# Rows of an output product: the gate row multiplied in at the copy out of PSUM, one VectorE operation for scale and residual

### Which function is being tuned?

```python
def rmsnorm(x, g):
    x32 = x.astype(jnp.float32)
    y = x32 * lax.rsqrt(jnp.mean(x32 * x32, axis=-1, keepdims=True) + EPS)
    return (y * g.astype(jnp.float32)).astype(x.dtype)

def mlstm_readout(h, o, norm_g, w_out):
    ...
    return y @ w_out

# second_block
    yx, yc = mlstm_mixer(hx, hc, m_in_w[j], m_in_b[j], m_norm_g[j], m_out_w[j], ctx_out)
    x = x + g1[..., None, :] * rmsnorm(yx, post_mix_g[i])
    hx = modulate(rmsnorm(x, pre_ffn_g[i]), sh2, sc2)
    yx = conv_ffn(hx, ffn_up_w[i], ffn_conv_w[i], ffn_conv_b[i], ffn_down_w[i], True)
    x = x + g2[..., None, :] * rmsnorm(yx, post_ffn_g[i])
```

### What does the change do?

VectorE makes the gate row before the first block instead of before the last. The copy out of PSUM becomes a multiplication by the gate row's columns, and the statistics are taken from PSUM instead of from the copy. Squared mean plus variance becomes one operation, and epsilon moves into ScalarE's root as its bias. Scaling by the reciprocal and adding the residual become one VectorE operation, which waits for the reloaded rows; GpSimd's eight additions there are gone. The last addition of the kernel, after the feed-forward part, stays on GpSimd.

```diff
             for t in range(NT):
-                tile_root(4, t)
+                act.wait_ge(s("st_v0"), NT * 4 + t + 1)
+                act.activation(sdv[:, t:t + 1], ve[:, t:t + 1], ACT.Sqrt, bias=eps_col).then_inc(s("st_s0"), 1)
                 if t >= 2:
                     new_rows(t - 2)
...
             def copy_out(j, t):
                 n, at = TT["mout"] + 8 * j + t, slice(HALF * j, HALF * j + HALF)
                 dve.wait_ge(t_ready, n + 1)
-                dve.tensor_copy(Q[:, t, at], PS[:, 4 + n % 4, 0:HALF]).then_inc(t_free, 1)
-                dve.wait_ge(t_free, n + 1)
-                mark(dve.bn_stats(st[:, 4 * t + j, :], Q[:, t, at]))
+                mark(dve.bn_stats(st[:, 4 * t + j, :], PS[:, 4 + n % 4, 0:HALF]))
+                dve.tensor_tensor(Q[:, t, at], PS[:, 4 + n % 4, 0:HALF], ROW[:, 0, at], ALU.mult).then_inc(t_free, 1)
 
             def branch_stats(t):
                 settled()
                 mark(dve.bn_aggr(mv[:, t, :], stf[:, 24 * t:24 * t + 24]))
                 settled()
-                mark(dve.tensor_tensor(ve[:, t:t + 1], mv[:, t, 0:1], mv[:, t, 0:1], ALU.mult))
-                settled()
-                dve.scalar_tensor_tensor(ve[:, t:t + 1], ve[:, t:t + 1], RMS_EPS, mv[:, t, 1:2], ALU.add, ALU.add).then_inc(s("st_v0"), 1)
+                dve.tensor_scalar(ve[:, t:t + 1], mv[:, t, 0:1], mv[:, t, 0:1], mv[:, t, 1:2], ALU.mult, ALU.add).then_inc(s("st_v0"), 1)
+
+            def add_gated(t):
+                tile_rstd(4, t)
+                dve.wait_ge(t_free, TT["mout"] + 24 + t + 1)
+                dve.scalar_tensor_tensor(XR[:, t, :], Q[:, t, :], rs[:, t:t + 1], XR[:, t, :], ALU.mult, ALU.add).then_inc(s("x_new"), 1)
...
+            gate_row(80)
             for j in range(3):
                 for t in range(NT):
                     copy_out(j, t)
-            gate_row(80)
+            dve.wait_ge(s("x_back"), 32)
             for t in range(NT):
                 copy_out(3, t)
                 branch_stats(t)
-                branch_scale(4, t)
+                add_gated(t)
                 if t >= 3:
                     new_rstd(t - 3)
...
-            def add_branch(i, tiles):
+            def add_branch():
 
-                for t in tiles:
-                    pool.wait_ge(s("b_norm"), NT * i + t + 1)
+                for t in range(NT):
+                    pool.wait_ge(s("b_norm"), t + 1)
                     pool.tensor_tensor(XR[:, t, :], XR[:, t, :], Q[:, t, :], ALU.add).then_inc(s("x_new"), 1)
...
-            pool.wait_ge(s("x_back"), 32)
             pool.memset(eps_col, RMS_EPS).then_inc(s("eps_ok"), 1)
...
-            add_branch(0, range(NT))
...
-            add_branch(1, range(NT))
+            add_branch()
```

### What does the profiler show before the change?

One profiled execution on the slowest core, in us unless ns is written; L12 is line 12 of the kernel. 1 busy time (PEld: TensorE's weight loads), 2 busy tenths in 40 slices (PEclk: granted clock), 3 DMA queues, 4 the chain that ended last, 5 costly groups with the idle time before them and its releaser, 6 DMA issues.

```text
span 3618.5 us, 37082 instructions
## 1 busy us (share of the span) xinstructions
PE 3262.2 (90%) x14921; PEld 2431.7 (67%) x14942; DVE 1458.7 (40%) x2577; ACT 885.6 (24%) x1549; POOL 724.9 (20%) x307
## 2 busy tenths in 40 slices
PE   4995888888689997999999989999997799999997
PEld 2452345555676896888888864447877778888886
DVE  3007699986342236222222263113463632222226
ACT  2012344445312212111111132102342422112211
POOL 2000000000421113333333330001111423223223
PEclk9997789899799998999999999999998899999999
DMA  6101210011212111111111131100003121211112
GB/s 150 44 24 58 82 36 24 24 36 35 59 59 99 36 37 41 47 47 58 46 46 46 47 137 47 47 26 6 22 1 123 36 64 47 58 47 46 46 47 93
DMA packets 173177, 187.53 MB, mean 52 GB/s; under 512 B 24267, under 2 KB 137803, under 8 KB 172668
## 3 DMA queue, kind: packets, MB, share of 16 engines
q1 hardware_dynamic: 163840, 173.00, 15.2%
q10 hardware_dynamic: 9212, 12.79, 1.1%
HBM read 172.09 MB, written 13.68 MB: 51 GB/s over the span
## 4 chain that ended last, share of the span: by engine, by line
PE 62%; issue 16%; DVE 11%; POOL 6%; ACT 3%; DMA 1%; POOLq 0%; ACTq 0%; SPq 0%; DVEq 0%
PE psum L631 9%; PE psum L632 9%; PE psum L633 9%; PE psum L624 7%; PE psum L614 6%; POOL weights_parts L2354 3%; PE psum L1024 3%; PE psum L744 3%; DVE x_cols L1746 2%; POOL region L2406 2%; DVE rows L1744 2%; PE psum L785 2%; PE psum L1044 2%; PE psum L738 2%; DVE x_rows L1691 1%
## 5 line engine op out<-in xcount | busy, mean ns | idle before, releaser
L2354 POOL TENSOR_TENSOR weights_parts<-weights,weights_parts 128x2048 fp32r<-128x2048 f32 (+1 forms) x81 | 372.5, 4599 | 916.2 <-ACT weights_parts L1183 916.2
L631 PE MATMUL psum<-x_cols_parts,weights_parts 128*128 128x512 f32 x1344 | 525.4, 391 | 13.4 <-POOL weights_parts L2354 11.0
L633 PE MATMUL psum<-x_cols_parts,weights_parts 128*128 128x512 f32 x1344 | 524.6, 390 | 0.0
L633 PE MATMUL psum<-weights_parts,region_parts 128*128 128x512 f32 (+1 forms) x1120 | 409.6, 366 | 0.0
L631 PE MATMUL psum<-weights_parts,region_parts 128*128 128x512 f32 x864 | 337.6, 391 | 6.8 <-DVE region_parts L2308 5.8
L632 PE MATMUL psum<-weights_parts,region_parts 128*128 128x512 f32 x864 | 337.1, 390 | 0.0
L631 PEld LDWEIGHTS psum<-x_cols_parts,weights_parts 128*128 128x128 f32 x1344 | 253.5, 189 | 67.2 <-issue 12.6
L633 PEld LDWEIGHTS psum<-x_cols_parts,weights_parts 128*128 128x128 f32 x1344 | 253.4, 189 | 52.8
L1183 ACT ACTIVATE weights_parts<-weights 128x2048 fp32r<-128x2048 f32 (+1 forms) x81 | 153.2, 1891 | 467.1 <-DMA region<-in_bup_h_dram 142.4
L631 PE MATMUL psum<-weights_parts,x_cols_parts 128*128 128x256 f32 x768 | 220.3, 287 | 28.4 <-POOL wide_parts L2384 12.2
L633 PEld LDWEIGHTS psum<-weights_parts,region_parts 128*128 128x128 f32 x1120 | 211.9, 189 | 33.9
(11 more groups left out here) (323 smaller groups left out, 5188.4 us busy)
## 6 DMA issues: line engine op xcount, KB each, us to landing
weights<-in_ada_w_dram SPq DMA_DIRECT2D x24, 1024.0 KB, 5.2
weights<-in_ffn_up_w_dram SPq DMA_DIRECT2D x42, 512.0 KB, 4.7
weights<-in_w_up_dram SPq DMA_DIRECT2D x16, 1024.0 KB, 5.0
weights<-in_w_down_dram SPq DMA_DIRECT2D x16, 1024.0 KB, 5.1
weights<-in_m_in_w_dram SPq DMA_DIRECT2D x7, 2048.0 KB, 7.8
weights<-in_ffn_down_w_dram SPq DMA_DIRECT2D x10, 1024.0 KB, 5.1
weights<-in_xa_wkv_dram SPq DMA_DIRECT2D x4, 2048.0 KB, 8.1
weights<-in_w_in_dram SPq DMA_DIRECT2D x3, 2048.0 KB, 17.8
```

The lines of the kernel that those rows point to most:

```text
L631: pe.matmul(o, lhsT=a_hi, rhs=b_hi, start=(first and i == 0), stop=False)
L633: m = pe.matmul(o, lhsT=a_lo, rhs=b_hi, start=False, stop=(last and i == len(terms) - 1))
L2354: pool.tensor_tensor(WLO[buf][:, 0:width], WRAW[buf][:, 0:width], WHI[buf][:, 0:width], ALU.subtract).then_inc(s("w_lo"), 1)
```

### How fast was the old version?

| what | value |
|---|---|
| time, median of 3 runs | 3622.05 us (3621.49 to 3622.98) |
| profiled execution, its own time | 3620.31 us |
| its span | 3618.5 us |
| busy share: TensorE, VectorE, ScalarE, GpSimd | 90%, 40%, 24%, 20% |
| 2812.5 to 2840.0 us: TensorE busy | 27.32 of 27.50 us |
| 2840.0 to 2858.0 us: TensorE busy | 3.60 of 18.00 us, granted clock 0.57 |
| 2840.0 to 2858.0 us: VectorE, ScalarE, GpSimd busy | 15.85, 11.16, 9.83 us |
| 2747.40 to 2766.45 us: GpSimd busy | one weight subtraction, 4.62 us |
| third block: copies start at | 2811.06, 2813.94 and 2816.82 us |

### What did the forecast say?

TensorE was taken to set the pace until the last block, where VectorE's chain of waits does. Savings of 8.4 us over seven steps and 1.8 at the first tile, together 10.2, gave 3611.8 us, 8 times in 10 between 3608.0 and 3615.5.

### Did it help?

About level: a run takes 0.33% less time than it did.

The changed kernel takes 3609.30 us (median of 20 runs, 3606.49 to 3618.86), the kernel before 3622.73 us in the same comparison (3619.92 to 3627.10). The ratio is 0.9967, 95% interval 0.9961 to 0.9974: faster by 0.33%. Single executions spread more than that: in the five of the changed kernel above 3614 us the granted clock of TensorE averaged 0.945 to 0.947, in the other fifteen (3606.49 to 3612.62 us) 0.949 to 0.952.

The account below looks back on a forecast made before the run.

Parts of the forecast that it names:

- The mechanism: Last block: the one-element multiplication on VectorE, 1.25 us, ends with GpSimd's addition, so that addition holds VectorE in every tile.
- The hold: Last block, each tile: VectorE's wait for GpSimd's addition, taken as 1.25 us, to go when that addition is removed.
- The pace: Time per tile in the last block: from 4.41 us to 3.21, saving 8.4 us over seven steps.
- 0.05 for ScalarE: Last block, each tile: 0.05 us added for the root's bias and the queue on ScalarE.
- The first tile: Last block: GpSimd's weight subtraction, no longer competing with the gate row, lets the first scaling start 1.8 us earlier.
- the new scale-and-add: Last block, VectorE: two full inputs like the old scaling, 1.28 us; the multiplication out of PSUM costs about the copy's time.
- On the path: After the last block's VectorE work: all 10.2 us count, since roots, scalings, transposes and first feed-forward product follow VectorE.
- The prediction's floor: Last block: TensorE's 2.88 us a tile, the limit that the pace would not reach.
- the gate row's delay: Earlier gate row, perhaps held by the weight subtraction: the four banks absorb some 3 us, elsewhere called 3.3 us.
- The way to a slower kernel: Banks don't absorb 3.3 us and the VectorE-ScalarE exchange turns serial: tiles stay at 4.4 us, time about 3625.4 us.
- The prediction's sum: Whole kernel: 8.4 us from seven steps and 1.8 us at the first tile, together 10.2 us saved.

### Why the time fell, and where the prediction was right

**Main cause: GpSimd's residual addition of 2.35 to 2.40 us held VectorE in seven of the eight tiles, and the change took the collision away.** With everything else of the change kept, putting an addition of that length back on GpSimd and the one-element multiplication back on VectorE brought the tiles from 3.02 to 4.42 us apart (4.41 in the kernel before) and the time to 3619.0 us. Seven tiles at 1.39 us less make 9.7 us of the 11.7 by which the stage became shorter in the trace; the other 2.0 lie at the first tile.

**The mechanism, as predicted.** The prediction read off the trace that the one-element multiplication of 1.25 us ended with GpSimd's addition (2842.37 and 2842.35 us), and so that it was a wait. That holds: without the addition the same instruction took 0.16 us, with it 1.25 to 1.38 in the kernel before and 1.5 to 1.6 in the changed one. The Trainium skill, "SBUF — State Buffer", section "Who interferes with whom", states that a VectorE instruction with two SBUF inputs contends with a GpSimd instruction that reads SBUF, and that whoever issues first blocks the other for the whole instruction. The traces agree: the multiplication of one element per partition, 0.16 us alone, waited out the rest of a 2.40 us addition.

**The hold has two parts, which the prediction took for one.** It counted the removal of GpSimd's addition as what ends the hold. The kernel before with only the one-element operations merged, GpSimd's additions kept, already came to 3.54 us a tile and 3615.8 us (ratio 0.9981): an operation with one full input (an operand read as a tensor) and two scalars (one value per partition) isn't held at all, 0.27 us beside the addition as without it. That is 0.87 of 1.39 us. In that kernel the next scaling, which has two full inputs from SBUF, still waited for the addition's end (1.48 to 1.61 us instead of 1.28); this and an earlier start of the one-element operation, in the next paragraph, are the other 0.52. In the changed kernel with only the addition put back, VectorE came to the scale-and-add earlier, waited longer there (1.75 to 1.86 us), and the tiles were 3.54 us apart too: in both kernels a tile is the addition (2.35 to 2.42 us), the scaling's work behind its end (1.07 to 1.08) and some 0.08 us to the next addition. This part goes when the addition leaves GpSimd, or when it is short: with an unused addition of 1.89 us the tiles were 3.06 us apart.

**The pace was mis-sized.** The prediction took 1.25 us for the hold from the 4.41 us of a tile, added 0.05 for ScalarE and came to 3.21; 3.02 was measured, so seven steps save 9.7 us, not 8.4. Three terms differ. These lines of VectorE's timeline before, in tile 4, show the steps:

```profile
2839.92 0.41 DVE L2226 COPY wide<-psum 128x256 f32<-128x256 f32 x1
...
2840.82 0.26 DVE L2232 BATCH_NORM_AGGREGATE mean_var<-stats 128x2 f32<-128x24 f32 x1
2841.12 1.25 DVE L2234 TENSOR_TENSOR var_eps<-mean_var 128x1 f32<-128x1 f32 x1
2842.40 0.16 DVE L2236 SCALAR_TENSOR_TENSOR var_eps<-var_eps,mean_var 128x1 f32<-128x1 f32 x1
2842.83 0.16 DVE L1679 RECIPROCAL rstd<-std 128x1 f32<-128x1 f32 x1 [0.27 <-ACT std L1198]
```

From the first operation on the PSUM tile to the one-element operation VectorE took 1.20 us before (2839.92 to 2841.12) and 0.95 after (2834.65 to 2835.60): the statistics no longer wait for the copy, and the multiplication out of PSUM runs while their result is awaited. These 0.25 us have no term in the prediction. The step of the held multiplication, to the start of the next operation, was 1.41 us in tiles 1 to 3 and 1.28 to 1.29 after them, 1.34 in the mean. And from the start of the last one-element operation to the reciprocal it took 0.43 us before and 0.63 after, so 0.20 where 0.05 had been added; this made up for part of the other two. Together they are the 1.39 (0.25 + 1.34 - 0.20). The 0.25 us count only with the hold gone: with the addition and the two operations put back, VectorE reached the multiplication earlier, waited 1.5 to 1.6 instead of 1.25 to 1.38 us, and the tiles were as far apart as before, 4.42 us.

**The first tile.** The prediction gave it 1.8 us, since the gate row would no longer slow GpSimd's weight subtraction. Its scale-and-add ended 2.0 us earlier than the scaling before (77.18 against 79.19 us from the first matmul), and the subtraction took 4.62 us instead of 5.69. Before, it had begun 0.02 us after the gate row's second operation (2818.88 against 2818.86 us) and taken 1.07 us longer: there GpSimd waited for VectorE. The picture was right; VectorE's own wait for the subtraction only moved from the one-element multiplication (3.24 us) to the scale-and-add (2.95 us). The gate row's second operation and the held multiplication, before:

```profile
2818.86 1.23 DVE L2215 TENSOR_TENSOR rows<-rows 128x1024 f32<-128x1024 f32 x1
...
2821.34 3.24 DVE L2234 TENSOR_TENSOR var_eps<-mean_var 128x1 f32<-128x1 f32 x1
```

**The addition on VectorE is free only because of the multiplication at the copy out.** The prediction said that the new scale-and-add costs what the old scaling did; it takes 1.28 us, as the scaling did, and the multiplication out of PSUM takes 0.41 us, as the copy did. With the eight additions given to VectorE as operations of their own, and nothing else changed, the tiles were 4.53 us apart and the kernel took 3623.8 us (ratio 1.0001): 1.23 us of addition for 1.1 us of hold.

**On the path.** All of it was, as said: VectorE ended 11.73 us earlier, and the first feed-forward matmul started 11.73 us earlier. The prediction's floor, TensorE's 2.88 us a tile, wasn't reached, and the four banks absorbed the gate row's delay of 3.5 us (the prediction had some 3 us in one place and 3.3 in another, without a sum). The way to a slower kernel that it named, banks that don't absorb the delay and an exchange with ScalarE that turns serial, didn't come about (the tiles came 3.02 us apart, not 4.4); its 3625.4 us also left out the 1.8 us of the first tile, which that way doesn't touch.

**Beyond the sum.** The prediction's sum saves 10.2 us, which gave 3611.8. The stage became 11.7 us shorter in the trace, and the medians lie 13.4 us apart (3609.3 us measured), 1.7 more than the stage gives. TensorE's clock moves by that much in this place (below); the runs don't settle how much of the median is its share.

### What carries over to other kernels?

When a tiny operation takes as long as a large one, compare its end with the end of GpSimd's instruction: if they agree, it is a wait, and its price isn't in its own work. Such a wait has two cures: an operation with one full input from SBUF (0.87 us of a tile here), and GpSimd work between VectorE's two-input operations that is short enough to fit, or none at all (the rest here); moving GpSimd's work to VectorE pays only if an operation that is there anyway can take it in. Small savings ahead of such a wait are worth nothing until the wait is gone: 0.25 us saved in each tile left the tiles 4.42 us apart here.

### What was not expected of the hardware?

GpSimd's addition of a 128x1024 row to itself took 1.89 us, of two different rows 2.35 to 2.40 us. That half a microsecond decided whether it fitted into the gap: the tiles were 3.06 us apart with the one and 3.54 with the other. Why the one is shorter isn't shown.

In the two profiled executions TensorE's clock first took back part of the gain and then returned more than that. The lines give the stretch and its length, the busy time of TensorE's matmuls (PE) and weight loads (PEld), VectorE, ScalarE and GpSimd, each with its count, then the granted clock, the DMA share and GB/s. They stand at the first feed-forward product and after a later wait of TensorE for GpSimd, of 2.8 us; before:

```profile
2868.00:2878.00 10.00, 9.31 (x51) 8.00 (x50) 6.02 (x12) 5.59 (x9) 0.00 (x0) 0.91 0.01 2
2962.00:2970.00 8.00, 7.51 (x20) 5.96 (x21) 2.14 (x2) 0.00 (x0) 0.36 (x1) 0.58 0.39 105
```

and after:

```profile
2858.00:2868.00 10.00, 9.40 (x37) 7.53 (x36) 5.08 (x10) 3.79 (x6) 0.00 (x0) 0.70 0.01 2
2952.00:2960.00 8.00, 6.36 (x28) 5.27 (x29) 3.29 (x2) 0.58 (x1) 1.51 (x1) 1.00 0.48 131
```

After the change the product's first matmuls ran at 1.2 GHz (granted clock 0.50 from 2860.0 to 2863.5 us; 0.43 us each, 0.23 at 2.4 GHz), and its first tile was read out 9.94 us earlier than before instead of 11.73, so 1.8 us went. After the later wait it was the kernel before that ran at 1.2 GHz (granted clock 0.50 from 2962 to 2966 us), and the distance between the traces grew by 2.9 us (GpSimd's subtractions start 8.85 us apart ahead of it, 11.75 behind). In each of the eight traces (the two kernels and six variants of them) the clock was at the lower level for 3 us or more at one of these two places and, but for the first matmul at most, full at the other: low at the product in the changed kernel, in the changed kernel with an unused addition on GpSimd (of 1.89 and of 2.40 us), and in the kernel before with its additions on VectorE; low after the wait in the kernel before and in the other three. In the two traces above TensorE had been busy for little over half of the time ahead of the product (5.04 of 8.00 us before, 5.28 of 9.00 after) and had waited 2.8 us at the later place, so its idle time alone doesn't tell which of the two it will be.
